# Layer 0's w2 converted to bfloat16 during its first up projection instead of during the attention

**Profiler page.** How to read it: one execution, slowest core, us unless ns; L and a number is a source line. 1 busy time by engine, 2 the same in 40 slices (tenths; PEclk the granted TensorE clock), 3 DMA queues, 4 the chain that set the end, 5 groups by cost and what they waited for, 6 DMA issues and landing times.

```text
span 1898.6 us, 36302 instructions; the slowest of 8 cores (1867.0 to 1898.6 us)
## 1 busy us (share of the span) xinstructions
PE 1789.7 (94%) x12527; PEld 978.9 (52%) x12527; DVE 1070.6 (56%) x2300; ACT 1045.4 (55%) x1479; POOL 223.7 (12%) x304
## 2 busy tenths in 40 slices
PE   5999999999988898899999999999999999999995
PEld 4676555566645565554444444444544444444442
DVE  4773456666656668776543555322628554255565
ACT  4553878888878788864340345135755453044411
POOL 0001233333333332000001000110000000000000
PEclk8887999999999999999999999999999999999997
DMA  8613998877989975224366343815004435024242
GB/s 207 177 46 71 169 199 149 160 137 138 192 171 230 225 161 122 60 88 156 117 185 133 99 156 117 150 31 93 12 20 146 151 147 176 1 104 149 105 154 89
DMA packets 126434, 246.42 MB, mean 130 GB/s; under 512 B 13872, under 2 KB 87856, under 8 KB 125488
## 3 DMA queue, kind: packets, MB, share of 16 engines
q0 software_dynamic: 85216, 86.53, 26.1%
q1 hardware_dynamic: 40896, 157.31, 25.3%
q10 hardware_dynamic: 144, 0.26, 0.0%
HBM read 241.44 MB, written 60.29 MB: 159 GB/s over the span
## 4 chain that ended last, share of the span: by engine, by line
PE 75%; DMA 7%; issue 6%; DVE 6%; ACT 4%; DVEq 0%; POOL 0%; ACTq 0%; SPq 0%; POOLq 0%
PE psum L785 28%; PE psum L831 12%; PE psum L660 9%; PE psum L643 5%; DMA wcs<-arena 3%; PE psum L869 3%; PE psum L842 3%; PE psum L850 3%; PE psum L713 2%; PE psum L514 1%; PE psum L705 1%; PE psum L495 1%; DMA arena<-dft 1%; ACT arena L1042 1%; PE psum L699 1%
## 5 line engine op out<-in xcount | busy, mean ns | idle before, releaser
L785 PE MATMUL psum<-arena 128*128 128x512 bf16 x2464 | 534.8, 379 | 2.7 <-DVE arena L1379 1.4
L785 PEld LDWEIGHTS psum<-arena 128*128 128x128 bf16 x2464 | 240.0, 98 | 294.9 <-issue 9.0
L660 PE MATMUL psum<-arena 128*128 128x129 bf16 x4096 | 316.5, 222 | 16.0 <-DVE arena L1348 14.9
L660 PEld LDWEIGHTS psum<-arena 128*128 128x128 bf16 x4096 | 253.2, 98 | 116.7 <-issue 87.5
L831 PE MATMUL psum<-arena 128*128 128x512 bf16 x1408 | 308.0, 379 | 0.0
L1537 DVE TENSOR_TENSOR arena<-psum,arena 128x512 f32<-128x512 f32 x264 | 180.7, 688 | 209.9 <-ACT arena L1068 163.8
L1038 ACT ACTIVATE arena<-psum 128x1024 bf16<-128x1024 f32 x244 | 243.2, 1022 | 73.6 <-PE psum L644 67.7
L1068 ACT COPY arena<-psum 128x512 f32<-128x512 f32 x264 | 152.1, 581 | 170.2 <-PE psum L785 169.8
L831 PEld LDWEIGHTS psum<-arena 128*128 128x128 bf16 x1408 | 136.8, 98 | 161.2
L643 PE MATMUL psum<-arena 64*128 64x512 bf16 x512 | 177.1, 383 | 30.2 <-ACT arena L1042 11.6
L1042 ACT ACTIVATE arena<-psum,arena 128x1024 bf16<-128x1024 f32 x168 | 180.7, 1112 | 37.6 <-PE psum L644 32.8
(11 more groups left out here) (169 smaller groups left out, 1921.2 us busy)
## 6 DMA issues: line engine op xcount, KB each, us to landing
arena<-wcs SPq DMA_DIRECT2D x88, 896.0 KB, 7.5
wcs<-arena POOLq DMA_DIRECT2D x132, 256.0 KB, 6.9
arena<-x SPq DMA_DIRECT2D x48, 512.0 KB, 7.0
arena<-w POOLq DMA_DIRECT2D x44, 512.0 KB, 8.1
w2s<-w POOLq DMA_DIRECT2D x44, 256.0 KB, 7.4
arena<-dft SPq DMA_DIRECT2D x8, 1024.0 KB, 8.7
out<-arena SPq DMA_DIRECT2D x15, 512.0 KB, 2.6
arena<-w2s SPq DMA_DIRECT2D x4, 1792.0 KB, 10.8
```

Source lines behind the costliest of these rows:

```text
L660: i = mm(psum[:, c0:c0 + 129], lhsT=Pb[G % 4][:, idx * 128:(idx + 1) * 128], rhs=Vp[h // 2][:, kt, h % 2, 0:129], start=(pos == 0 and idx ...
L785: i = mm(bank(b), lhsT=left[:, kk, :], rhs=right[:, kk, :], start=(first and kk == 0), stop=(kk == 3), skip_group_check=True)
```

**Old kernel.**

| what | before |
|---|---|
| median of 3 runs (lowest to highest) | 1893.33 us (1886.54 to 2132.31) |
| the profiled execution: its time, span of its slowest core (6) | 1899.95 us, 1898.6 us |
| spans of the eight cores | 1867.0 to 1898.6 us |
| TensorE busy, share of the span | 94% |
| VectorE, ScalarE busy | 56%, 55% |
| software DMA queue (GpSimd), hardware queue (SyncE): share of 16 engines | 26.1%, 25.3% |
| first matmul of the up projection, core 6 and core 1 | 831.0 us, 802.0 us |

**Computes.**

```python
D_MODEL, D_FF, SEQ, BATCH = 1024, 2816, 4096, 4

def swiglu(h, w1, w3, w2):
    return (jax.nn.silu(h @ w1) * (h @ w3)) @ w2

def reference(x, ...):
    h = x
    for i in range(2):
        hn = rms_norm(h, norm_mix_g[i])
        m = even_mixer(hn, ...) if i == 0 else odd_mixer(hn, ...)
        h = h + m
        hn = rms_norm(h, norm_ffn_g[i])
        h = h + swiglu(hn, ffn_w1[i], ffn_w3[i], ffn_w2[i])
    return rms_norm(h, final_norm_g)
```

**Modification.** The conversions of layer 0's w2 are taken out of the loop over the 44 units. They are put behind that loop on the same queue, three after each column pair of the first up projection: tile j is issued once the last product ("P3") of pair j // 3 is done, so pairs 0 to 7 release the 22 tiles. The transfers themselves, and all other instructions, are the same.

```diff
@@ -1717,8 +1717,6 @@
                 if u + 1 < 4 * NP:
                     raw_load(u + 1)
                 raw_store(u)
-                if u % 2:
-                    w2_to_bf16(0, u // 2)
                 if u == WV23_AT:
                     pool.wait_ge(*side.at("dft", 3, 3))
                     nc.gpsimd.dma_start(out=wv23, in_=rows(w_in_d[:, 1792:2048])).then_inc(*wside_in["v23"].up16())
@@ -1727,6 +1725,9 @@
                     nc.gpsimd.dma_start(out=w_oa, in_=rows(w_out0_d[512:1024, :])).then_inc(*wside_in["oa"].up16())
 
 
+            for j in range(NJ):
+                pool.wait_ge(*grp.at("P3", 1, 0, 0, j // 3))
+                w2_to_bf16(0, j)
             for j in range(16):
                 pool.wait_ge(*grp.at("d", 0, 0, j % 8, j // 8))
                 w2_to_bf16(1, j)
```

**Outcome.** The kernel needs nearly the same time, 0.46% less.

The changed kernel takes 1881.76 us (median of 20 runs), the kernel before 1891.13 us in the runs beside it. The ratio is 0.9954, with a 95% interval of 0.9943 to 0.9966: about 8.7 us less, clear of the noise and far inside 2%.

What follows compares the result with a forecast made beforehand. It took TensorE to be held by VectorE, and VectorE now and then by DMA. Minus 15 us in the attention and 3 us of added waits made minus 12 us; with another core perhaps ending last, 1880 us, between 1861 and 1897 us.

Steps and rivals of the forecast that it cites:

- the sum of minus 12 us: Whole kernel: minus 15 us in the attention and 3 us allowed for TensorE waits; likeliest time put at 1880 us.
- The price of a conversion, 2.1 us of DMA time: Down projection: 34 of 54 us of DMA time, shared by 16 conversions of the same size, make 2.1 us each.
- The gain in the attention: Attention, core that ends last: most of VectorE's 17.7 us wait for the table's stores should go, minus 15 us.
- 1 us of DMA time less in a unit of 12 us: Attention: taking 22 conversions out of the queue removes about 1 us of DMA time from each 12 us unit.
- The allowance of 3 us in the up projection: First eight pairs: three added conversions each, 6.4 us of DMA time, fit barely; 3 us of TensorE waits allowed.
- The feared case: Up projection: each table lands behind its pair's conversions, 14 us after issue, nothing gained in the attention; about 1910 us.
- The feared lateness in each of eight pairs: First eight pairs of the up projection: tables land 2 us too late in each, leaving TensorE idle.

**Why the prediction was right.**

The predicted time was 1880 us with a range of 1861 to 1897 us; measured were 1881.76 us. The prediction ran: with the conversions out of the attention the stores into the weight table land sooner, VectorE waits less before it overwrites its sums, and TensorE waits less for VectorE (minus 15 us); in the up projection the conversions make some weight tables late (plus 3 us). The direction and this path held; two sizes were off, and they partly cancelled. That the time came within 2 us of the forecast is in part luck: the forecast started from 1893.33 us, the kernel before took 1891.13 us beside the changed one, and the sum of minus 12 us stands against a measured gain of 8.7 us.

**The main cause.** Moving the conversions shortened the attention, because VectorE's sums waited less for the stores of the sums before them: 5.3 instead of 10.4 us in the mean of the eight cores, and the attention went from 646.5 to 640.5 us. On cores 0 to 5, without the two cores whose clock was low at the start of the attention in the trace before, the wait was 6.1 instead of 8.1 us and the attention 641.1 instead of 644.9 us: this one pair of traces alone would be thin evidence. Eight kernels carry it, with one trace each; the last column is the attention less both waits, all in us and as means of the cores.

| kernel | conversions or copies beside the table's stores | VectorE's wait for stores | TensorE's wait for tables | attention | less both waits |
|---|---|---|---|---|---|
| before | 22 conversions | 10.4 | 1.1 | 646.5 | 634.9 |
| changed | none | 5.3 | 1.5 | 640.5 | 633.8 |
| changed, conversions at the attention's end | none | 3.6 | 1.4 | 637.8 | 632.8 |
| before, sums 10% further apart | 22 conversions | 0.7 | 1.0 | 636.2 | 634.5 |
| changed, sums 10% further apart | none | 0.7 | 0.2 | 635.3 | 634.4 |
| changed, half copies on SyncE's queue | 22 copies of 256 KB | 9.3 | 4.8 | 649.2 | 635.2 |
| changed, whole copies on SyncE's queue | 22 copies of 512 KB | 18.4 | 3.4 | 655.3 | 633.5 |
| before, conversions doubled | 44 conversions | 26.0 | 3.7 | 663.1 | 633.4 |

The attention ranges over 28 us, the last column over 2.4 us: the attention is about 634 us and these two waits. VectorE's wait stands in this sum for what it did to TensorE, and that has two parts. TensorE idled less in the attention, 46.8 instead of 51.4 us in the mean, and its wait for VectorE's bias products accounts for that (7.7 instead of 12.3 us). And its granted clock was nearer to full: the missing clock, (1 - granted clock) times time, summed over windows of 20 us, fell from 6.0 to 3.6 us. With the conversions doubled the two are 64.7 and 11.8 us, with the sums 10% further apart 44.8 and 1.1 us; the attention less both is 586.6 to 590.5 us in all eight kernels. So part of what such a wait costs shows as clock, and the prediction had no term for it.

The strongest single proof is the kernel before with its sums 10% further apart. It keeps every conversion, from 520 to 660 us its DMA engines are 0.91 busy in the mean (0.92 before), and yet its attention is 10 us shorter.

**The price of a conversion, 2.1 us of DMA time, held.** It was worked out from the down projection; the DMA share of the attention fell by just that (47 us for 22). In the up projection, on core 6, the share rose from 0.38 to 0.75 of some 145 us, 2.4 us each.

**The gain in the attention was put too high: 15 us, where the cores gained 6.0 us in the mean (3.8 us on cores 0 to 5) and core 6 10.5 us (651.7 to 641.2).** The 15 us were nearly all of core 6's wait of 17.7 us; from 1 us of DMA time less in a unit of 12 us the prediction concluded that the wait would go, without working out how much of it would be left. That core was not typical: on cores 0 to 5 the same wait was 4.9 to 11.2 us. Core 6 ended last not for that wait alone. It began the attention at 179.3 us where cores 0 to 5 began at 162.7 to 166.4 us, a delay from before the stage that the change touches, and the low clock behind that delay reached some 25 us into its attention, so that of its 10.5 us about half (5.6 us, estimated from the missing clock) is not the change's. And the wait halved, it did not go: without conversions the DMA engines are still 0.86 busy from 520 to 660 us in the mean, and 5.3 us of waiting are left. That conversions and plain transfers in different queues delay each other fits what the Trainium skill says in "DMA: Bandwidth & Descriptors", section "Issuing engines are not separate DMA queues": transfers issued by several engines run on the same 16 DMA engines and interleave. The copies on SyncE's queue, which raised the wait from 5.3 to 18.4 us, agree. The prediction spoke of GpSimd's queue and of full DMA engines and did not tell the two apart; these copies show that load from another queue is enough to delay the stores.

**The allowance of 3 us in the up projection was more than was needed.** The prediction allowed 3 us of TensorE waits for late tables; they were 0.4 us in the mean. The traces of before and after differ by 1.4 us in this stage, but that doesn't repeat: the four kernels with conversions in the up projection took 146.1, 144.7, 144.7 and 145.3 us, the four without 144.7, 144.9, 145.1 and 145.5 us. The feared case, a table landing 14 us after its issue, did occur (15.3 us at the longest on core 6, 14.5 us on core 0), and cost core 0 a wait of 1.3 us, once. The feared lateness in each of eight pairs did not come: the median landing rose only to 9.0 us on core 6, and a pair lasts 13.2 us (144.7 us for 11; the prediction had 12 to 13).

**What stays open.** The ratio stands for 6.4 to 10.8 us on the core that ends last, while the two stages of a mean core gained 4.6 us in one pair of traces (6.0 less 1.4). The core that ends last is another one from execution to execution, with its own waits, so the two numbers need not agree. Many executions of one comparable kernel bring them together: with the conversions moved to the attention's end, beside no store of the table, the mean core took 1868.6 us (7 executions) and that of the kernel before 1876.5 us (10, on the same chip), 7.9 us less; the core that ends last took 8.2 us less (1876.0 against 1884.2 us). So the 4.6 us of one pair of traces may well be too small. Open is also whether a conversion's place in GpSimd's queue adds to its load, whether the load acts in the DMA engines or at the device memory behind them, and why a half copy on SyncE's queue, with 0.8 us of DMA time against a conversion's 2.1 us, brought nearly the same wait (9.3 against 10.4 us).

**What to carry to other kernels.**

In this kernel a transfer beside the critical work cost next to nothing for the DMA time it took, but much for the wait of an engine that needed another transfer to land by a set time. So look for who waits for a landing, and first give that one more slack: here one constant in the spacing of the sums was worth 10 us of attention in the mean core, the moved conversions 6 us (in the time of the whole kernel the two cannot be told apart). And price a wait by all cores, not by the one that ended last, whose place may come from something the change doesn't touch.

**What was not expected of the hardware.**

In the profiled execution of the kernel before, cores 6 and 7 ran at a granted clock of 0.81 (of 2.4 GHz) through all of the opening stage. The windows of core 6:

```profile
0.00:60.00 60.00, 38.41 (x287) 28.05 (x288) 30.58 (x73) 25.71 (x45) 4.29 (x10) 0.81 0.91 220
60.00:120.00 60.00, 56.87 (x499) 41.77 (x497) 43.83 (x107) 33.30 (x57) 0.00 (x0) 0.81 0.39 118
120.00:180.00 60.00, 59.05 (x419) 41.80 (x417) 29.41 (x60) 22.17 (x37) 1.00 (x2) 0.81 0.09 24
```

Core 0 of the same execution, with as much TensorE work in its first 60 us (38.1 us), had 0.86, then 1.00 and 0.97. From 50 us on the 0.81 does not look like a mean of the levels of 1.2 and 2.4 GHz: on core 6 each window of 10 us from 50 to 180 us reads 0.81, and from 60 to 160 us the products of 128x512 at L495 took 434 to 438 ns each, against 378 to 390 ns on core 0. The clock was full again at some 205 us, when the attention had begun. Core 6 began the attention some 15 us after cores 0 to 5, more than the change is worth. What set the lower clock is not shown by any run here.
